# Attention turns: the two short query tiles of a head joined in one turn in its middle, and the next head's preparation put in other turns

## What was changed

- The two sample tiles of a head become one turn, turn 4 of nine: each tile has its own scores and its own exponentials (two of 256 columns), but the row maximum, the transposition (four blocks in one bank), the copy and the low part are done once for both. There are 72 turns.
- The pair of sample tiles is the third of a head's five pairs, not the last. The value products move to turns 2, 4, 6, 7 and turn 0 of the next head.
- The next head's keys and queries alternate: keys in turns 0, 2 and 7, queries in 1, 3 and 4. Their sums of squares are split over turns 5 and 6. The value tiles for the next pair of heads move too.
- A head's first scores wait for three of the six prepared parts, its sample turn for all six.
- The work of the Hyena norm and of weight splitting that runs beside the turns gets new turn numbers.

```diff
@@ -40,6 +40,14 @@
 SEG = [(0, 0, LP), (LP + 1, LP, LS)]
 
 
+TURNS = 9
+SAMPLE = 4
+TILE = [0, 1, 2, 3, 8, 4, 5, 6, 7]
+PAIR = [(0, 0), (0, 1), (1, 0), (1, 1), (2, 0), (3, 0), (3, 1), (4, 0), (4, 1)]
+LAST = [1, 3, 4, 6, 8]
+PAIR_COL = [0, 256, LP + 1, 512, 768]
+STEP_OF = {(0, True): 0, (0, False): 1, (1, True): 2, (1, False): 3, (2, False): 4, (2, True): 5}
+VALUE_TURN = {0: 0, 2: 1, 1: 2}
 B_IN = 0
 B_ATT = B_IN + 16
 B_OUT = B_ATT + 7
...
@@ -461,7 +469,7 @@
 
         def operand_step(j, i, key):
 
-            return 6 * j + (i + 3 if key != (j == 0) else i)
+            return 6 * j + STEP_OF[i, key] if j else i + (0 if key else 3)
 
         def query_bank(j, i):
 
@@ -469,12 +477,37 @@
 
         def half_count(n):
 
-            return n // 10 * 18 + (2 * (n % 10) if n % 10 < 8 else 8 + n % 10)
+            h, t = n // TURNS, n % TURNS
+            return h * 17 + 2 * t - (1 if t > SAMPLE else 0)
 
         def halves(n):
 
             k = half_count(n)
-            return [(k, 0, 4), (k + 1, 4, 4)] if n % 10 < 8 else [(k, 0, 2)]
+            return [(k, 0), (k + 1, 4)] if n % TURNS != SAMPLE else [(k, 0)]
+
+        def pair(n):
+
+            gi, u = PAIR[n % TURNS]
+            return n // TURNS * 5 + gi, u
+
+        def pair_end(g):
+
+            return g // 5 * TURNS + LAST[g % 5] + 1
+
+        def turned_part(t, g, n, kt):
+
+            if n % TURNS == SAMPLE:
+                return t[g % 2][:, 0:BANK].rearrange("p (k q) -> p k q", k=4)
...
@@ -1050,25 +1083,30 @@
 
             def prepare(j, t):
 
-                if 1 <= t <= 3:
-                    operand_hi(j, t - 1, False)
-                if t < 3:
-                    query_square(j, t)
-                if 5 <= t <= 7:
-                    operand_hi(j, t - 5, True)
+                if t in (1, 3, 8):
+                    operand_hi(j, t // 2 if t < 8 else 2, True)
+                if t in (2, 4, 5):
+                    operand_hi(j, {2: 0, 4: 1, 5: 2}[t], False)
+                if t in (1, 3, 4):
+                    query_square(j, {1: 0, 3: 1, 4: 2}[t])
+                if t == 8 and j % 2 and j < 7:
+                    value_hi(j // 2 + 1, 0)
                 if t >= 7 and j % 2 == 0:
-                    value_hi(j // 2, t - 7)
+                    value_hi(j // 2, 2 if t == 7 else 1)
 
             def exponentials(n):
 
-                h, t = n // 10, n % 10
-                w = LP if t < 8 else LS
+                h, t = n // TURNS, TILE[n % TURNS]
                 act.wait_ge(s_max, n + 1)
                 if n >= 2:
                     act.wait_ge(t_mm, half_count(n - 1))
-                fn(ex[n % 2][:, 0:w], ps[:, n % 2 * 1024:n % 2 * 1024 + w], ACT.Exp,
-                   bias=nmax[:, n % 2:n % 2 + 1], scale=rinv[:, h % 2 * 10 + t:h % 2 * 10 + t + 1],
-                   accum_out=lsum[:, h * 10 + t:h * 10 + t + 1]).then_inc(s_exp, 1)
+                for e in range(2 if t == 8 else 1):
+                    w = LS if t == 8 else LP
+                    c, m = n % 2 * 1024 + e * LS, n % 2 * 2 + e
+                    ins = fn(ex[n % 2][:, e * LS:e * LS + w], ps[:, c:c + w], ACT.Exp,
+                             bias=nmax[:, m:m + 1], scale=rinv[:, h % 2 * 10 + t + e:h % 2 * 10 + t + e + 1],
+                             accum_out=lsum[:, h * 10 + t + e:h * 10 + t + e + 1])
+                ins.then_inc(s_exp, 1)
...
@@ -1108,33 +1146,36 @@
             act.wait_ge(qs_mm, 1)
             middle_tap(15)
             exponentials(0)
-            for n in range(80):
-                h, t, g, u = n // 10, n % 10, n // 2, n % 2
+            for n in range(TURNS * NH):
+                h, t = n // TURNS, n % TURNS
+                g, u = pair(n)
                 if g >= 2 and u == 0:
                     act.wait_ge(pv_mm, g - 1)
-                for k, kt, kn in halves(n):
+                for k, kt in halves(n):
                     act.wait_ge(t_mm, k + 1)
-                    fn(pth[g % 2][:, :].rearrange("p (k q) -> p k q", k=8)[:, kt:kt + kn, u * P:(u + 1) * P],
-                       bank(4 + k % 2, kn * P).rearrange("p (k q) -> p k q", k=kn), ACT.Copy).then_inc(t_hi, 1)
-                if n + 1 < 80:
+                    fn(turned_part(pth, g, n, kt), bank(4 + k % 2).rearrange("p (k q) -> p k q", k=4), ACT.Copy
+                       ).then_inc(t_hi, 1)
+                if n + 1 < TURNS * NH:
                     exponentials(n + 1)
-                if n >= 3 and u == 1:
-                    output_lo(g - 1)
+                if n >= TURNS and t == 1 or t in (3, 5, 8):
+                    output_lo(5 * h + {1: -1, 3: 0, 5: 1, 8: 3}[t])
                 if h < 7:
                     prepare(h + 1, t)
-                if h in (0, 2, 4) and t == 3:
+                if t == 6:
+                    output_lo(5 * h + 2)
+                if h in (0, 2, 4) and t == 6:
                     split_att(B_ATT + 1 + h, (v_mm, 3 * (h // 2) + 3) if h else (mm_done, J_IN + 16))
-                if h in (0, 2, 4) and t == 5:
+                if h in (0, 2, 4) and t == 7:
                     split_att(B_ATT + 2 + h, (pq_mm, 3 * h + 6))
-                if 64 <= n < 68:
-                    hyena_square(n - 64)
-                if 68 <= n < 72:
-                    hyena_hi(n - 68)
...
@@ -1388,11 +1429,12 @@
                 operand_lo(0, i, False)
             query_scale(0)
             for j in range(1, NH):
-                for i in range(3):
+                for i in range(2):
+                    operand_lo(j, i, True)
                     operand_lo(j, i, False)
+                operand_lo(j, 2, False)
                 query_scale(j)
-                for i in range(3):
-                    operand_lo(j, i, True)
+                operand_lo(j, 2, True)
 
             pool.wait_ge(norm_var, 1)
...
                                 v5[:, ta:tb, :, 0, :].bitcast(F32), ALU.subtract).then_inc(v_lo, 1)
 
             def prepare(j, t):
 
-                if t < 3:
-                    query(j, t)
-                elif t == 3:
+                if t in (0, 2, 7):
+                    key(j, t // 2 if t < 7 else 2)
+                if t in (1, 3, 4):
+                    query(j, {1: 0, 3: 1, 4: 2}[t])
+                if t == 6:
                     query_sums(j)
-                elif t < 7:
-                    key(j, t - 4)
-                elif j % 2 == 0:
-                    value_lo(j // 2, t - 7)
+                if t == 8 and j % 2 and j < 7:
+                    value_lo(j // 2 + 1, 0)
+                if t >= 7 and j % 2 == 0:
+                    value_lo(j // 2, 2 if t == 7 else 1)
 
             def output(g):
 
-                h, gi = g // 5, g % 5
+                h = g // 5
                 dve.wait_ge(o_cp, g + 1)
-                c = h // 2 * TZ + (256 * gi if gi < 4 else LP + 1)
+                c = h // 2 * TZ + PAIR_COL[g % 5]
                 V.tensor_tensor(om[64 * (h % 2):64 * (h % 2) + 64, c:c + 256],
-                                bank(6, 256)[0:64, :], oc[:, :], ALU.add).then_inc(o_ev, 1)
+                                pair_out(0, 64), oc[:, :], ALU.add).then_inc(o_ev, 1)
 
             def greatest(n):
 
-                h, t = n // 10, n % 10
-                w = LP if t < 8 else LS
+                h, t = n // TURNS, TILE[n % TURNS]
                 dve.wait_ge(s_mm, n + 1)
                 if n >= 2:
                     dve.wait_ge(s_exp, n - 1)
                 if t == 0:
                     dve.wait_ge(rinv_ready, h + 1)
-                st.link(V.tensor_reduce(gmax[:, n % 2:n % 2 + 1], ps[:, n % 2 * 1024:n % 2 * 1024 + w], AX.X,
-                                        ALU.max))
-                V.tensor_scalar(nmax[:, n % 2:n % 2 + 1], gmax[:, n % 2:n % 2 + 1],
-                                rinv[:, h % 2 * 10 + t:h % 2 * 10 + t + 1], -1.0, ALU.mult, ALU.mult
-                                ).then_inc(s_max, 1)
+                m, c = n % 2 * 2, h % 2 * 10 + t
+                if t < 8:
+                    st.link(V.tensor_reduce(gmax[:, m:m + 1], ps[:, n % 2 * 1024:n % 2 * 1024 + LP], AX.X, ALU.max))
+                    V.tensor_scalar(nmax[:, m:m + 1], gmax[:, m:m + 1], rinv[:, c:c + 1], -1.0, ALU.mult, ALU.mult
+                                    ).then_inc(s_max, 1)
+                else:
+                    st.link(V.tensor_reduce(gmax[:, m:m + 2], ps[:, n % 2 * 1024:n % 2 * 1024 + BANK].rearrange(
+                        "p (e k) -> p e k", e=2), AX.X, ALU.max))
+                    V.scalar_tensor_tensor(nmax[:, m:m + 2], gmax[:, m:m + 2], -1.0, rinv[:, c:c + 2], ALU.mult, ALU.mult
+                                           ).then_inc(s_max, 1)
 
...
@@ -2155,19 +2203,19 @@
             normed(15)
             greatest(0)
             greatest(1)
-            for n in range(80):
-                h, t, g, u = n // 10, n % 10, n // 2, n % 2
-                for k, kt, kn_ in halves(n):
+            for n in range(TURNS * NH):
+                h, t = n // TURNS, n % TURNS
```

(166 more changed lines are left out.)

## The computation

```python
def attend(qi):
    s = jnp.einsum('bqhd,bkhd->bhqk', qi, k, preferred_element_type=F32) * scale
    p = jax.nn.softmax(s, axis=-1)
    return jnp.einsum('bhqk,bkhv->bqhv', p.astype(v.dtype), v)
# around it, for each layer
q = (_rmsnorm(q_lat, q_a_norm_w) @ w_q_b).reshape(B, L, N_HEADS, QK_DIM)
kv = (_rmsnorm(kv_lat, kv_a_norm_w) @ w_kv_b).reshape(B, L, N_HEADS, QK_NOPE + V_DIM)
q = _rmsnorm(q, q_norm_w)
k = _rmsnorm(k, k_norm_w)   # then rotary on the last 32 columns of q and k
mix = jnp.concatenate([_rmsnorm(y_hy, hy_out_norm_w), _rmsnorm(y_mla, mla_out_norm_w)], axis=-1)
x = x + mix @ w_out
```

## Where the time went without the edit

| what | value |
|---|---|
| time, median of 3 runs | 1889.04 us (1887.23 to 1894.2) |
| profiled execution: its time; its span | 1893.93 us; 1892.0 us |
| TensorE busy, whole span | 1790.4 us, 95% |
| VectorE, ScalarE, GpSimd busy | 1329.9, 730.0, 400.7 us |
| granted TensorE clock, mean of the span | 0.968 |
| granted clock in eight stretches from 443 to 773 us, about a head each | 0.92, 0.92, 0.96, 0.96, 0.95, 0.92, 0.94, 0.94 |

### One profiled run, no edit

The page is one execution under the profiler, slowest core; times in us unless marked ns, Lnnn a source line. Parts: engine busy times, 40 slices in busy tenths (PEclk is TensorE's granted clock), DMA queues, the critical chain, the costliest instruction groups (busy, mean ns, idle before and its releaser), DMA issues.

```text
span 1892.0 us, 26479 instructions
## 1 busy us (share of the span) xinstructions
PE 1790.4 (95%) x10568; PEld 1615.8 (85%) x10568; DVE 1329.9 (70%) x1709; ACT 730.0 (39%) x1153; POOL 400.7 (21%) x256
## 2 busy tenths in 40 slices
PE   7999999988889998999699999999799999999999
PEld 5566888777778787887599999999799999999887
DVE  4794576857787778577765555555699889897644
ACT  6112221245666667324433333333333333332611
POOL 0000000003221121000021222221747475660000
PEclk9999999988999998999799999999899999999999
DMA  9223254231010001442032222224622232302021
GB/s 360 84 69 122 75 211 130 81 126 55 20 39 22 15 3 77 151 112 92 28 123 100 95 89 101 94 101 164 228 95 107 84 118 84 118 1 73 23 77 79
DMA packets 58461, 181.01 MB, mean 96 GB/s; under 512 B 6827, under 2 KB 7585, under 8 KB 57828
## 3 DMA queue, kind: packets, MB, share of 16 engines
q1 hardware_dynamic: 58340, 179.33, 26.8%
HBM read 135.96 MB, written 43.35 MB: 95 GB/s over the span
## 4 chain that ended last, share of the span: by engine, by line
PE 78%; DVE 12%; ACT 4%; DMA 3%; issue 3%; SPq 1%; POOL 0%; DVEq 0%; ACTq 0%; POOLq 0%
PE ps L3062 41%; PE ps L2559 17%; PE ps L2932 4%; PE ps L2959 3%; PE ps L2943 2%; PE ps L2618 2%; DVE K L1531 2%; PE ps L2645 1%; PE ps L2853 1%; PE ps L2657 1%; DVE ptl L2163 1%; PE ps L2606 1%; DVE gmax L2125 1%; PE ps L2865 1%; DMA wst<-wb 1%
## 5 line engine op out<-in xcount | busy, mean ns | idle before, releaser
L3062 PE MATMUL ps<-rV,ringh 128*128 128x320 f32 x1248 | 237.7, 313 | 13.2 <-issue 13.2
L3062 PE MATMUL ps<-rU,ringh 128*128 128x320 f32 x1088 | 208.2, 314 | 12.6 <-DVE ringl L2330 9.6
L3062 PEld LDWEIGHTS ps<-rV,ringh 128*128 128x128 f32 x1248 | 198.7, 190 | 14.7 <-issue 14.6
L3062 PEld LDWEIGHTS ps<-rU,ringh 128*128 128x128 f32 x1088 | 173.7, 191 | 14.2 <-DVE ringl L2330 10.0
L2347 DVE TENSOR_TENSOR fH<-ps,fH 128x640 f32<-128x640 f32 x112 | 90.8, 823 | 128.8 <-PE ps L3062 128.8
L2559 PE MATMUL ps<-XL,wh 128*128 128x512 f32 x708 | 179.6, 363 | 0.0
L2559 PE MATMUL ps<-XH,wh 128*128 128x512 f32 (+1 forms) x612 | 164.9, 378 | 8.8 <-DVE XL L1554 3.0
L2559 PE MATMUL ps<-XH,wl 128*128 128x512 f32 (+1 forms) x612 | 154.5, 361 | 0.0
L3062 PE MATMUL ps<-rV,ringl 128*128 128x320 f32 x624 | 144.0, 312 | 0.0
L2559 PEld LDWEIGHTS ps<-XH,wh 128*128 128x128 f32 x612 | 104.8, 191 | 42.7 <-issue 20.8
L3062 PE MATMUL ps<-rH,ringh 128*128 128x320 f32 x736 | 140.0, 313 | 0.0
(11 more groups left out here) (392 smaller groups left out, 3875.9 us busy)
## 6 DMA issues: line engine op xcount, KB each, us to landing
hd<-fH SPq DMA_DIRECT2D x64, 320.0 KB, 2.3
wst<-wb SPq DMA_DIRECT2D x34, 512.0 KB, 3.4
wst<-wm SPq DMA_DIRECT2D x30, 512.0 KB, 3.7
fU<-hd SPq DMA_DIRECT2D x32, 320.0 KB, 4.1
w2b<-wm SPq DMA_DIRECT2D x16, 512.0 KB, 7.6
fH<-hd SPq DMA_DIRECT2D x24, 320.0 KB, 4.3
wraw<-wm SPq DMA_DIRECT2D x14, 512.0 KB, 3.9
xraw<-xT SPq DMA_DIRECT2D x8, 640.0 KB, 10.5
```

Source lines behind the costliest of these rows:

```text
L3062: ins = mm(out[:, c, :], a[:, w], two(b(xs[kk]))[:, c, :], start=kk == 0 and a is h and b is hi_of, stop=kk == 3 and a is l)
```

## A guess before measuring

The prediction took TensorE to set the pace in the turns. Waits removed (-20 us), a better clock (-5) and a longer end (+2) summed to -23 us, giving 1866 us, with 1852 to 1882 as the range.

## Measured

The kernel now needs 1.4% less time.

After the change the kernel takes 1864.66 us (median of 4 runs, 1860.67 to 1866.33) against 1890.63 us before (1887.23 to 1894.2): 26 us less, ratio 0.9859, 95% interval 0.9834 to 0.9885. The prediction was 1866 us with 1852 to 1882 as its range.

What follows compares the result with a forecast made beforehand.

Steps and rivals of the forecast that it cites:

- Idle time at the end of a head: TensorE's waits in the turns, 29.0 us, nearly all at the end of a head: 20 us of them to go.
- The 6.0 us at GpSimd: TensorE's wait for GpSimd's last low part of the next head's keys: all 6.0 us go, as scores stop waiting for last keys.
- the nearer limit: VectorE, at 81% of the turns' time already, becomes the nearer limit, so 9 of the other 23.0 us of waits stay.
- The clock term: TensorE's clock in the turns: sums in two parts and the seam filled save 0.7 us a head, -5 us.
- The end of the turns: Last pair a full one instead of a sample one, and a longer deferred value product: +2 us.
- The way to a slower kernel: VectorE falls behind, TensorE waits half of 1.26 us in each of 72 turns: 45 us, about 1905 us; chance of slower 0.05.

## Looking back

### Why the prediction was right, and which of its terms were off

**The main cause.** The change made the kernel faster by 26 us because a head has one short turn instead of two in a row. A short tile gives TensorE only short scores and, in its own turn, only two transpositions, while it still has to pass through copy, maximum, exponentials and low part on the other engines; TensorE catches up with those engines and waits. The test is the kernel with the two tiles joined, the joined turn still at the end of a head and the next head's queries, sums and keys in their old order: it took 1871.8 us against 1893.7 us before, 21.9 of the 26 us. TensorE's waits for low parts went from 14.2 to 3.2 us, and its idle time in the turns to 16.0 us, the same as after the whole change. Joining also takes work off VectorE (266.6 to 261.5 us in the turns); no run separates that from the turn saved. Left as two turns and only moved to the middle of the head, the tiles kept those waits (15.7 us), and the kernel took 1882.8 us against 1891.3, 8.5 us less: there the wait for the next head's last key part went, and the clock was better.

**Idle time at the end of a head: named rightly, its size too large.** The prediction read 29 us of waits in the turns, caused by short turns and by the wait for the next head's last key part, and expected 20 us of them to go. TensorE's idle time in the turns fell from 31.4 to 16.0 us, 15.4 us. One of its readings was off: of the two waits that it put before the transpositions of the short tiles, the first, 1.37 us, stands before eight transpositions, which are those of the last full tile. Short scores are made two turns ahead of their tile, so the lack of work begins there. What was left held a new wait of 4.2 us that the prediction did not see: the last query products now come two turns later, a load of Hyena rows is issued behind them, and ScalarE waited 3.55 us for it in the middle of the turns, with TensorE behind it. In the joined kernels that kept the new order of preparation ScalarE had the same wait of 3.6 us, and TensorE one of 4.2 to 5.3 us behind it; in the two with the old order ScalarE never waited for these rows.

**The 6.0 us at GpSimd went, but the reason given was not needed for it.** The prediction said that this wait goes because a head's first scores no longer ask for the last keys. In the kernel with the tiles only moved, the first scores still asked for all six parts in unchanged turns, and the wait was down to 0.5 us; in the kernel that only joined them it was gone, with all six parts asked for as well. There the keys and the first scores both come one turn earlier, with the same distance between them. In both kernels fewer short turns stand between the last key part and the first scores than before, which is the likeliest reason, read from the order of the turns. Asking for three parts was not tried alone; in the whole change it is what lets the last key part come as late as turn 7.

**VectorE did not become the nearer limit.** The prediction kept 9 of 23 us as waits for that reason. VectorE is busy 260.86 of 293.9 us after the change, 89%, and yet TensorE waits for its low parts only 5.3 us in eight heads. The waits for low parts and exponentials that were left, 12.6 us, are the 4.2 us behind the load and 8.4 us in the first and the last two heads: near 9, but by luck.

**The clock term was too small in the turns.** The prediction counted on 5 us, 0.7 us a head, from cutting the sums in two and filling the end of the head; it priced eight transpositions behind twenty narrow products. Two things were off. In the kernel before, slow transpositions (1.62 to 1.95 us) stand behind four of the seven pieces only. And the lower level did not end with them: the first scores behind them were slow too (the first row is at the upper level, ahead of the piece, the second behind it):

```profile
544.65 0.70 PE L2932 MATMUL ps<-kh,qh 128*128 128x512 f32 x2
...
549.68 1.20 PE L2932 MATMUL ps<-kh,qh 128*128 128x512 f32 x2
```

In the profiled executions the granted clock in the turns rose from 0.94 of 330.4 us to 0.98 of 293.9; half the time at the lower level is lost, so that (1 - clock) times the stretch is about 20 us before and 6 after, some 14 less, to within 3 us, as two digits tell no more. The busy time fell by 21.1 us: the clock, 1.4 us of value products that moved behind the turns, and some 6 us that stay open. With the sums of squares in one piece of twenty the changed kernel took 1872.1 instead of 1864.7 us, and transpositions behind four of the seven pieces took 1.21 to 1.74 us instead of 1.07. At four runs the intervals overlap, and part of the longer turns is idle time (20.3 us against 16.0), so the share of the split sums in the whole time is likely and not shown. The place of the joined turn counts too: moving the two tiles to the middle, without joining them, already raised the clock in the turns to 0.98, with the sums in pieces of twenty.

**The end of the turns was under-sized.** The prediction added 2 us for a full pair at the end and a longer last value product. In the profiled execution 11.0 us came back there: twelve more value products, 1.4 us at the 0.12 us from start to start that the timeline shows for each, and the rest the clock, which stood at 0.85 instead of 0.97. With the output's sums of squares cut into pieces of ten with wide products between them, the stretch took 68.1 instead of 77.8 us and the whole kernel 1853.6 instead of 1864.7 us. The pieces of twenty are not enough by themselves: the kernel before has the same four, each in 2.29 us at the upper level, and TensorE has no idle time there either. Three kernels with the sample pair last took 66.8 to 67.1 us at 0.97; four with a full pair last took 71.4 to 77.8 us at 0.85 to 0.93. So what the prediction priced at 2 us, a full pair at the end, is what cost the time, together with the long pieces. How it does so stays open.

The Trainium skill, TensorE: Matmul & The Clock Gate, section What's actually happening, says that the gate follows how busy TensorE has been of late. The trace agrees in part: after TensorE's wait of 4.18 us eight transpositions took 1.97 us instead of 1.07. But in 25 us at 0.56 the recorded busy time was 25.00 us, so busy time in the profile does not foretell the level, and the measurement decides.

**Why the sum was right all the same: misses that cancelled.** In the turns more came off than forecast (36.5 against 25 us), though less of it as idle time, and behind them more came back (11.0 against 2). That 1864.7 us lies so near 1866 is luck in part. Taken over all runs, clock and rest can be told apart roughly: the span times (1 - granted clock) is 53.4 us on average over 13 runs before and 48.0 over 4 after, a loss 5.4 us smaller, and the span times the clock fell from 1837.6 to 1814.3, by 23.3 us. The forecast for the two was 5 and 18 us. The clock's loss scatters between 45 and 65 us from run to run before, and between 43 and 52 after, so its 5.4 us are uncertain by about 3, and the 23.3 by about 2. For the kernel with the tiles joined only, that part is 1817.1 us against 1837.0 in the runs beside it: 19.9 us, most of the 23.

**The way to a slower kernel** that was named, VectorE falling behind in every turn, did not happen: in the 180 us from 490 to 670 us TensorE's recorded waits come to 0.9 us.

**What stays open.** Place and new preparation together brought no further fall of idle time, but took the turns from 306.4 us (tiles joined only) to 293.9 in single profiled executions, at a clock of 0.95 and 0.98; 4.2 of the 16.0 us still idle are the wait behind the load, which they brought. The two act on each other: with the joined turn at the end of a head, the new preparation made TensorE's idle time in the turns longer, 24.0 us against 16.0 with the old one, and its busy time shorter, 279.9 us against 290.4, at a clock of 0.98 against 0.95. Undone one at a time they cost 10.0 and 7.5 us in the turns, while the whole kernels took 1867.4 and 1870.3 us with intervals that overlap that of the change. How much each is worth to the whole is not settled beyond that.

### What to carry to other kernels

A pipeline of turns over several engines can have a least length for a turn, set by the chain through the other engines and not by TensorE's work; join work items that are shorter than that before you look for a better place for them. When a stretch gets shorter, look at once at the one behind it for what was given back, and read the granted clock of both beside their busy time. Narrow products in long pieces can be worth cutting up with wide ones between, even where TensorE is never idle and the same pieces did no harm in the kernel before.

### What the runs showed of the hardware

The clock fell with no idle time at all: with 80 two-column products in four pieces of twenty, nine products of 512 columns between the pieces, the changed kernel had a granted clock of 0.56 over 25 us, and with the same 80 in eight pieces of ten 1.00. The same work can go either way: in the kernel before, the four pieces of twenty took 2.29 us each, in the changed one the first took 2.29 and the three others 4.26. The level is not the same in each run: the kernel that only joined the tiles ran in 1861.0 us at a mean clock of 0.980 and in 1876.7 us at 0.969, and the changed kernel with the output's sums in pieces of ten in 1852.9 to 1855.9 us at 0.981 to 0.982.

Joined work is cheaper on VectorE as well. One maximum over both sample tiles, from the groups after, takes 681 ns, where each of the two took 416 ns before:

```profile
L2125 DVE TENSOR_REDUCE gmax<-ps 128x1 f32<-128x256 f32 x16 | 6.7, 416 | 0.0
```

```profile
L2174 DVE TENSOR_REDUCE gmax<-ps 128x2 f32<-128x512 f32 x8 | 5.5, 681 | 0.0
```

The Trainium skill, VectorE: DVE Perf Modes, section Rules for kernel authors, says to keep the number of VectorE operations small. The trace agrees: 681 against 832 ns for two. It is a small part of the result, 1.2 us in eight heads.
